# Inverse roots turned by transpositions, and the high products of two feed-forward tiles ahead of the second norm's end

**Profile.** One profiled execution on the slowest core, in us unless ns is written; L12 is line 12 of the kernel. 1 busy time (PEld: TensorE's weight loads), 2 busy tenths in 40 slices (PEclk: granted clock), 3 DMA queues, 4 the chain that ended last, 5 costly groups with the idle time before them and its releaser, 6 DMA issues.

```text
span 500.5 us, 7535 instructions; the slowest of 8 cores (496.4 to 500.5 us)
## 1 busy us (share of the span) xinstructions
PE 485.0 (97%) x2990; PEld 429.8 (86%) x2990; DVE 289.0 (58%) x464; ACT 274.0 (55%) x468; POOL 22.7 (5%) x41
## 2 busy tenths in 40 slices
PE   2898999999999999999999999999999999999997
PEld 1887899999898999989898888888888888888885
DVE  1676434577655267666357566666866466556613
ACT  2558644658556273858586553675564446444511
POOL 2200000000000004000000010000000000000000
PEclk8899999999999999999999999999999999999999
DMA  6997437140402212040004774546336633663002
GB/s 91 247 323 284 166 108 250 68 168 1 169 0 86 86 65 103 12 158 1 2 1 173 283 256 147 204 157 217 146 143 251 232 132 143 251 221 115 2 1 84
DMA packets 12564, 69.42 MB, mean 139 GB/s; under 512 B 1392, under 2 KB 1904, under 8 KB 4976
## 3 DMA queue, kind: packets, MB, share of 16 engines
q1 hardware_dynamic: 12528, 68.93, 40.1%
HBM read 67.88 MB, written 1.05 MB: 138 GB/s over the span
## 4 chain that ended last, share of the span: by engine, by line
PE 90%; SPq 4%; DMA 2%; DVE 1%; DVEq 1%; ACT 1%; issue 0%
PE pj L912 19%; PE pj L913 19%; PE pj L914 19%; PE misc L981 13%; PE misc L982 6%; PE st_bank L981 4%; SPq L576 3%; PE st_bank L1026 3%; DMA w_raw<-w 2%; PE st_bank L982 2%; PE misc L1016 1%; SPq L587 1%; PE misc L1165 1%; PE misc L1104 1%; PE misc L1007 1%; DVE x_mid L1492 1%
## 5 line engine op out<-in xcount | busy, mean ns | idle before, releaser
L1217 DVE TENSOR_TENSOR w_lo<-w_raw,w_hi 128x2048 fp32r<-128x2048 f32 x44 | 99.7, 2290 | 52.2 <-ACT w_hi L693 52.2
L912 PE MATMUL pj<-x_hi,w_hi 128*128 128x256 f32 x320 | 93.0, 291 | 7.5 <-DVE w_lo L1231 7.5
L981 PE MATMUL misc<-h_lo_hi,w_hi 128*128 128x512 f32 (+1 forms) x272 | 95.3, 395 | 0.0
L913 PE MATMUL pj<-x_lo,w_hi 128*128 128x256 f32 x320 | 91.4, 286 | 0.0
L914 PE MATMUL pj<-x_hi,w_lo 128*128 128x256 f32 x320 | 91.4, 285 | 0.0
L693 ACT ACTIVATE w_hi<-w_raw 128x2048 fp32r<-128x2048 f32 x44 | 82.5, 1904 | 10.1 <-DMA w_raw<-w 9.8
L982 PE MATMUL misc<-h_lo_hi,w_lo 128*128 128x256 f32 (+1 forms) x272 | 75.4, 277 | 0.0
L912 PEld LDWEIGHTS pj<-x_hi,w_hi 128*128 128x128 f32 x320 | 62.3, 195 | 9.9 <-DVE w_lo L1231 9.0
L912 PE MATMUL pj<-w_hi,x_hi 128*128 128x512 f32 (+1 forms) x168 | 64.2, 382 | 1.6 <-DVE f_o L1261 1.6
L914 PE MATMUL pj<-w_hi,x_lo 128*128 128x512 f32 (+1 forms) x168 | 62.9, 375 | 0.0
L913 PE MATMUL pj<-w_lo,x_hi 128*128 128x512 f32 (+1 forms) x168 | 62.9, 374 | 0.0
(11 more groups left out here) (200 smaller groups left out, 706.6 us busy)
## 6 DMA issues: line engine op xcount, KB each, us to landing
w_raw<-w SPq DMA_DIRECT2D x44, 1024.0 KB, 6.0
x_raw<-xT SPq DMA_DIRECT2D x7, 1024.0 KB, 4.8
x_sq<-x_nat SPq DMA_DIRECT2D x7, 1024.0 KB, 4.8
w_raw<-w SPq DMA_DIRECT2D x16, 256.0 KB, 10.3
x_mid<-x_nat SPq DMA_DIRECT2D x1, 1024.0 KB, 4.8
y<-x_mid SPq DMA_DIRECT2D x4, 256.0 KB, 2.2
x_raw<-xT SPq DMA_DIRECT2D x3, 256.0 KB, 9.5
n2w<-n2w SPq DMA_DIRECT2D x1, 512.0 KB, 5.6
```

Of the source, the lines that this page charges most:

```text
L912: pe.matmul(to, still[0], moving[0], start=start, stop=False, skip_group_check=True)
L913: pe.matmul(to, still[0], moving[1], start=False, stop=False, skip_group_check=True)
L981: pe.matmul(halves[:, :, rows], still_hi, h2_both[:, :, k, rows], start=start, stop=False, skip_group_check=True)
L1217: dve.tensor_tensor(w_lo[s][:], w_raw[s][:], w_hi[s][:].bitcast(F32), ALU.subtract).then_inc(w_ready, 1)
```

**Starting point.**

- time, median of 3 runs: 502.93 us (502.06 to 516.91)
- profiled execution, its own time: 502.26 us
- its span on the slowest core: 500.5 us
- TensorE busy: 485.0 us (97%)
- VectorE, ScalarE, GpSimd busy: 289.0, 274.0, 22.7 us
- chain that ended last: TensorE 90%, DMA queue 4%, DMA 2%, VectorE 1%
- granted TensorE clock, mean of each core: 0.990 to 1.000

**Task.**

```python
def _rmsnorm(t, w):
    t32 = t.astype(jnp.float32)
    y = t32 * lax.rsqrt(jnp.mean(t32 * t32, axis=-1, keepdims=True) + RMS_EPS)
    return (y * w.astype(jnp.float32)).astype(t.dtype)
...
        x = x + (jnp.concatenate([ya, yb], axis=-1) @ w_out[layer]).astype(x.dtype)
        h = _rmsnorm(x, norm2_w[layer])
        gate, up = jnp.split(h @ w_gate_up[layer], 2, axis=-1)
        x = x + ((jax.nn.silu(gate) * up) @ w_down[layer]).astype(x.dtype)
```

**Modification.** The rows of inverse roots are made by `transpose` in place of `matmul`. The high and the low products of gate and up become two functions. `gu_early` does high products alone: all 16 of tile 0, then 16 of tile 1 (10 ahead of the second half's `h2` steps, 6 behind them), each for the first 128 tokens. The `gu` steps of tiles 0 and 1 do the high products of the second half, and the low products for all 256 tokens. Tile 1 accumulates in two of the banks that the output projection used, `pj`, so the first down product waits until they are read. The layout of the normed tokens puts low and high of each k side by side.

```diff
-    add(("wo", 3, 1, 1), ("xa", 1, 1), ("xb", 1), ("gu_early", 0, 2 * KT - 2), ("xd", 1), ("wl", FFN_CHUNKS[1]))
-    add(("h2", 1, 0), ("gu_early", 2 * KT - 2, 2 * KT), ("h2", 1, 1), ("hl", 1, 0), ("hl", 1, 1))
+    add(("wo", 3, 1, 1), ("xa", 1, 1), ("xb", 1), ("gu_early", 0, 0, 2 * KT), ("gu_early", 1, 0, 10), ("xd", 1), ("wl", FFN_CHUNKS[1]))
+    add(("h2", 1, 0), ("h2", 1, 1), ("gu_early", 1, 10, 2 * KT), ("hl", 1, 0), ("hl", 1, 1))
...
-    h2_both = over_late("h2_lo_hi", [P, 2, KT, TB], F32R)
-    h2_lo, h2_hi = h2_both[:, 0, :, :], h2_both[:, 1, :, :]
+    h2_both = over_late("h2_lo_hi", [P, KT, 2, TB], F32R)
+    h2_lo, h2_hi = h2_both[:, :, 0, :], h2_both[:, :, 1, :]
...
+    def gu_bank(ff, up):
+
+        return pj[up] if ff == 1 else gu_banks[2 * (ff % 2) + up]
...
-        def gate_up_product(ff, up, k, rows, start, stop):
-
-            halves = gu_bank[2 * (ff % 2) + up][:].rearrange("p (two t) -> p two t", two=2)
-            still_hi, still_lo = weights(f"GU{ff}", k, slice(up * P, (up + 1) * P), 2 * P)
-            pe.matmul(halves[:, :, rows], still_hi, h2_both[:, :, k, rows], start=start, stop=False, skip_group_check=True)
-            return pe.matmul(halves[:, 0, rows], still_lo, h2_hi[:, k, rows], start=False, stop=stop, skip_group_check=True)
+        def gate_up_high(ff, up, k, rows, start):
+
+            halves = gu_bank(ff, up)[:].rearrange("p (two t) -> p two t", two=2)
+            still = weights(f"GU{ff}", k, slice(up * P, (up + 1) * P), 2 * P)[0]
+            pe.matmul(halves[:, :, rows], still, h2_both[:, k, :, rows], start=start, stop=False, skip_group_check=True)
+
+        def gate_up_low(ff, up, k, stop):
+
+            still = weights(f"GU{ff}", k, slice(up * P, (up + 1) * P), 2 * P)[1]
+            return pe.matmul(gu_bank(ff, up)[:, 0:TB], still, h2_hi[:, k, :], start=False, stop=stop, skip_group_check=True)
...
-                    last = pe.matmul(to[:, t * P:(t + 1) * P], rs[:, step[1], t:t + 1].broadcast_to([P, P]), ident[:], start=True, stop=True)
+                    last = pe.transpose(to[:, t * P:(t + 1) * P], rs[:, step[1], t:t + 1].broadcast_to([P, P]), ident[:])
...
             elif kind == "gu_early":
-                pe.wait_ge(w_ready, w_count("GU0"))
-                pe.wait_ge(s0_ready, 1)
-                for n in range(*step[1:]):
+                ff = step[1]
+                pe.wait_ge(w_hi_ready, NTH["wh", f"GU{ff}"])
+                if ff == 0:
+                    pe.wait_ge(s0_ready, 1)
+                else:
+                    pe.wait_ge(mid_ready, 2)
+                for n in range(*step[2:]):
                     up, k = n // KT, n % KT
                     if up == 0 and k % KH == 0:
                         wait_misc_read(pe, ("h2", 0, k // KH))
-                    gate_up_product(0, up, k, slice(0, P), start=(k == 0), stop=False)
+                    gate_up_high(ff, up, k, slice(0, P), start=(k == 0))
             elif kind == "gu":
...
-                for up in range(2):
-                    for k in range(KT):
-                        if ff == 0 and up == 0 and k % KH == 0:
-                            wait_misc_read(pe, ("h2", TT - 1, k // KH))
-                        rows = slice(P, TB) if ff == 0 else slice(0, TB)
-                        last = gate_up_product(ff, up, k, rows, start=(ff > 0 and k == 0), stop=(k == KT - 1))
+                rows = slice(P, TB) if ff < 2 else slice(0, TB)
+                for k0 in (0, KH) if ff == 0 else (0,):
+                    if ff == 0:
+                        wait_misc_read(pe, ("h2", TT - 1, k0 // KH))
+                    for up in range(2):
+                        for k in range(k0, k0 + KH if ff == 0 else KT):
+                            gate_up_high(ff, up, k, rows, start=(ff >= 2 and k == 0))
+                            last = gate_up_low(ff, up, k, stop=(k == KT - 1))
                 last.then_inc(gu_full, 1)
             elif kind == "dn":
...
                 if ff == 0:
                     pe.wait_ge(mid_ready, 2 * TT)
+                    pe.wait_ge(gu_read, 2)
```

More of the change, by code:

```diff
@@ L484, in build_in @@
     misc = [bank(f"misc{i}") for i in range(N_MISC)]
-    gu_bank = [st_bank] + [misc[(MISC_AT[("h2", 0, 1), ""] + i) % N_MISC] for i in range(N_MISC)]
+    gu_banks = [st_bank] + [misc[(MISC_AT[("h2", 0, 1), ""] + i) % N_MISC] for i in range(N_MISC)]
+    def gu_bank(ff, up):
+        return pj[up] if ff == 1 else gu_banks[2 * (ff % 2) + up]
     consts_in, causal_in = sem("consts_in"), sem("causal_in")
@@ L888, in _ @@
                 for up in range(2):
-                    act.activation(small_part[ff % 2][:, up, :], gu_bank[2 * (ff % 2) + up][:, 0:TB], ACT.Copy).then_inc(small_copied, 1)
+                    act.activation(small_part[ff % 2][:, up, :], gu_bank(ff, up)[:, 0:TB], ACT.Copy).then_inc(small_copied, 1)
                 act.wait_ge(gate_summed, ff + 1)
@@ L1479, in _ @@
                     dve.wait_ge(small_copied, 2 * ff + up + 1)
-                    dve.tensor_tensor(gu_sum[ff % 2][:, up, :], small_part[ff % 2][:, up, :], gu_bank[2 * (ff % 2) + up][:, TB:2 * TB], ALU.add).then_inc(said, 1)
+                    dve.tensor_tensor(gu_sum[ff % 2][:, up, :], small_part[ff % 2][:, up, :], gu_bank(ff, up)[:, TB:2 * TB], ALU.add).then_inc(said, 1)
                 dve.drain()
```

**Estimate beforehand.** TensorE, busy 97% of the span with 90% of the chain of waits, was taken to bound the kernel. Terms of 1.8 + 0.1 + 0.3 + 1.8 summed to 4.0 us less; predicted 498.6 us, range 495.5 to 501.5.

**After the run.** Run time went down by 0.53%.

The kernel after took 500.7 us (median of 15 runs, 498.25 to 514.21) beside 502.99 us for the kernel before; the ratio is 0.9947, 95% interval 0.9933 to 0.9962, that is 2.7 us less (1.9 to 3.4). The medians hold some runs with a whole die slowed down, which the ratio leaves out.

What follows compares the result with a forecast made beforehand.

Steps and rivals of the forecast that it cites:

- The prediction's sum: Whole kernel: 1.8 + 0.1 + 0.3 + 1.8 = 4.0 us less, for a time of 498.6 us.
- That a slot costs nearly the same for 128 and 256 columns: TensorE's gate and up products: a weight switch costs about 0.115 us whether 128 or 256 columns follow.
- not 1.8: Tile 0's products around the second norm: 48 for 64, so 16 slots of 0.115 us go, 1.8 us less.
- not 0.1 less: Tile 1's products: 48 slots take 5.5 us where 16 pairs took 5.6, so splitting it is nearly free.
- 0.3 was forecast: Second norm: six early products fit TensorE's wait for VectorE's subtraction; some 0.3 us of idle time behind it may close.
- the forecast 2.2 us: Gain around the second norm, from the terms 1.8 + 0.1 + 0.3 us.
- That tile 1 supplies the work in place of the dropped slots: Before the second norm's first products: 26 slots (3.0 us) of early work where 28 (3.2 us) stood.
- The feed-forward sum: Feed-forward part around the second norm: terms of 1.8, 0.1 and 0.3 us less, 2.2 us in all.
- VectorE's splits as the way to a loss: First down product: weight splits delay reading tile 1's banks, TensorE idles some 5 us, about 504 us; slower by over 2%: 0.01.
- The rounds' sum: Inverse roots' rows: transpositions halve 0.45 us a round, 8 x 0.22 = 1.8 us less, nearly all on TensorE's path.
- as half expected: Layout of normed tokens: shortening 352 pairs of 0.35 us by a few ns would give 1 to 2 us, half expected unseen.

Runs made afterwards that it cites:

- the early products alone: The whole change, but with the inverse roots' rows made by matmuls as in the kernel before; ratio 0.9956, interval 0.9943 to 0.9970.

**Why the time fell by 2.7 us, and not by 4.0.**

The prediction's sum was 4.0 us less, in a range of 1.4 to 7.4 less; 2.7 us (1.9 to 3.4) was measured. The predicted time, 498.6 us, lies 4.3 us under the 502.93 us that it started from; the 0.3 us between stands in no term. The direction held, and both gains came where the sum had them. But the terms were mis-sized, two new waits took back some 0.25 us each, and of the 3.4 us that the median core gained 0.7 did not reach the time of the slowest.

**The main cause is TensorE's issue slots, in two places.** A slot is the time from the start of one matmul, with its weight load, to the start of the next. Around the second norm, tile 0's low products done once for all 256 tokens instead of once for each half left out 16 slots, and tile 1's early products kept TensorE busy in their place: from the norm's first product to tile 2's first took 16.95 us for 19.00, a gain of 2.05 us, and the same (16.95) with this part alone. In the eight rounds of the recurrence, the rows of inverse roots as transpositions took 0.22 us a round for 0.45. From the first of these rows to the last took 217.3 us for 218.9, 1.6 us less, and 217.3 with this part alone; that is on cores where TensorE did not wait in the first round for VectorE's `f_o`, a wait that differed from core to core by up to 2.1 us.

**The gain around the norm is not one of fewer weight loads.** Tiles 0 and 1 had 64 and 32 products, each with its load, and have 48 and 48, so 96 in both kernels. What changed is how full they are: 32 low products of 128 columns became 16 of 256, and tile 1's 16 high products of 512 columns became 32 of 256.

**That a slot costs nearly the same for 128 and 256 columns was right, but the terms built on it were off both ways.** A pair of a high product with 256 columns and a low one with 128 took 0.23 us from start to start; with 256 columns in both, 0.24. So a slot of the new kind takes 0.12 us, where the prediction reckoned 0.115. Tile 0's 48 slots then take 5.8 us where its 64 took 7.4: 1.6 less, not 1.8. Tile 1's 48 take 5.8 us where its 16 pairs took 5.6: some 0.1 more, not 0.1 less. What is left of the 2.05 us, some 0.5 by subtraction, falls to idle time and to the places where TensorE goes from one kind of product to another; 0.3 was forecast. That the gain up to tile 2 came so near the forecast 2.2 us is in part luck. The Trainium skill, "TensorE: Matmul & The Clock Gate", section "LDWEIGHTS (loading the stationary operand)", gives a load by its columns over 1.2 in ns; for 128 columns that is 107 ns, an estimate by that page. The trace's slots, 115 to 120 ns, are 8 to 13 ns longer; that the load sets them was not tested by a run.

**That tile 1 supplies the work in place of the dropped slots was right, and is what makes the gain.** With tile 0's low products done once but tile 1 left whole, TensorE idled 0.92 us before the norm's second half and 0.78 us behind it, where the kernel before lists 0.2 to 0.4 us in all; the stretch took 18.76 us, and 0.24 us of the 2.05 was left. Both waits were for VectorE: its part of the norm sets when tile 0's second half can begin, so only work that can run earlier counts there.

**The feed-forward sum was 2.2 us, and 1.8 arrived at the end.** After the 2.05 us gained by tile 2, 0.25 us was given back: TensorE, 2 us earlier, came to tile 3 before VectorE had split its weights, and the first load waited 0.39 to 0.45 us on every core. The prediction had named VectorE's splits as the way to a loss, but at the first down product, held up until tile 1's results are read, and with 5 us. That did not happen: the first down product came 5.65 us after tile 2's first in both kernels. With tile 1 left whole, so that TensorE came late again, core 0 showed no such wait: 14.03 us from tile 2's first product to the second down product, beside 14.32 with the whole change and 14.07 before.

**The rounds' sum was 1.8 us, and 1.6 arrived.** The prediction took nearly all of the 1.8 us to lie on TensorE's path, with no new wait. The records themselves were worth that, 16 at 0.11 us, but a wait of 0.2 to 0.3 us for ScalarE's copy of the turned queries came in: TensorE shows it on every core of the three kernels that have the transpositions, and on no core of the three that make the rows by matmuls. Else the path was as forecast: each of the rows' matmuls done three times made the rounds 6.5 us longer and the kernel 1.32% slower (1.10 to 1.53), 6.6 us for records worth 7.0. An fp32 product by the identity took 0.225 us, at a granted clock of 1.00, which is 2.4 GHz; the transposition took half of that. The Trainium skill, "FP8 and Floating Point Precision", section "TensorE Precision Notes", says that true fp32 takes four passes through the array. By that page, four times 128 columns at 2.4 GHz are an estimate of 0.21 us, and the trace's 0.225 is close to it.

**The new layout brought nothing, as half expected.** A pair of 512 and 256 columns took 0.35 us with low and high of each k side by side, as it did with all low values ahead of all high ones. The prediction counted 352 such pairs; 320 remain, as tiles 0 and 1 no longer have them.

**The rest lies between an ordinary core and the slowest one.** Over the runs that the ratios rest on, the median span of all cores was 498.1 us before and 494.7 with the whole change, 3.4 us less. Taking only cores whose mean granted clock was 0.997 or more, it was 498.0 us before, 496.1 with the transpositions alone, 495.7 with the early products alone and 494.3 with both: 1.9, 2.3 and 3.7 us less. The time, which is the slowest core's, fell by 2.7 (1.9 to 3.4). The start of the rounds differed between cores from 33.1 to 37.0 us before and from 33.0 to 36.7 after, and one core of the profiled execution before, with a mean granted clock of 0.990 and the longest wait for `f_o` (2.1 us), took 222.7 us for rounds that took the median core 219.7. Such differences make the slowest of eight cores some 3 us slower than the median one, 3.0 before and 3.3 after in the mean; whether their share differs between the two kernels, or the missing 0.7 us is chance, stays open.

**What to carry to other kernels.**

Where a matmul of 128 columns costs as much as one of 256 (0.115 and 0.12 us here), count slots by how full they are: a pass over all tokens for the price of one over half of them is a saving, and splitting one whole tile in two costs little (0.24 us for two products of 256 columns, 0.23 to 0.24 for one of 512) if the first half of it fills a wait. A dropped slot in front of a wait is worth little until other work moves into it (0.24 us of 2.05 here): list what could run there before counting the gain. Work out the gain by stretches within one core, since the slowest of eight cores can hide part of what the median core has gained (0.7 of 3.4 us here).

**What was not expected of the hardware.**

A matmul by the identity in fp32 and a transposition differ in their weight loads too: the loads' records were 190 ns long for the matmuls and 134 ns for the transpositions. A TensorE that is one to two us earlier meets the other engines at places with under half a microsecond of slack, and gave back some 0.25 us twice, once to ScalarE's copy and once to VectorE's split, though VectorE and ScalarE are busy only 58% and 55% of the span.
